# First attention: scores of head s+2 issued in front of head s's turns, its maximum in front of head s's copy, turned tiles in three banks in rotation

**Trace summary.** How to read it: one execution, slowest core, us unless ns; L and a number is a source line. 1 busy time by engine, 2 the same in 40 slices (tenths; PEclk the granted TensorE clock), 3 DMA queues, 4 the chain that set the end, 5 groups by cost and what they waited for, 6 DMA issues and landing times. The chain is left out here.

```text
span 2747.3 us, 38398 instructions
## 1 busy us (share of the span) xinstructions
PE 2618.1 (95%) x15152; PEld 2168.3 (79%) x15152; DVE 1725.2 (63%) x2664; ACT 1056.8 (38%) x2005; POOL 827.5 (30%) x570
## 2 busy tenths in 40 slices
PE   7999999999999999999989989999999999989998
PEld 5789888878866798888878768866587888868886
DVE  5302575777544513775765554958847777699997
ACT  4201233666623301234656334268624222233331
POOL 0000100234541001101326410036213666566664
PEclk9999999999999999999999999999999999999999
DMA  7322222136565313321255431100300444544441
GB/s 286 107 82 80 81 77 81 48 84 214 186 230 200 111 64 85 90 89 53 67 187 182 158 122 48 41 16 1 146 12 31 164 146 150 187 163 136 145 155 68
DMA packets 184322, 314.12 MB, mean 114 GB/s; under 512 B 29283, under 2 KB 110869, under 8 KB 178897
## 3 DMA queue, kind: packets, MB, share of 16 engines
q1 hardware_dynamic: 162416, 296.33, 32.3%
q10 hardware_dynamic: 21728, 15.35, 1.8%
HBM read 235.47 MB, written 70.92 MB: 112 GB/s over the span
## 5 line engine op out<-in xcount | busy, mean ns | idle before, releaser
L1100 PE MATMUL ps<-xn_hi_sb,ft_hi_sb 128*128 128x512 f32 (+1 forms) x720 | 264.0, 367 | 1.6 <-DVE ft_lo_sb L1585 1.6
L1101 PE MATMUL ps<-xn_lo_sb,ft_hi_sb 128*128 128x512 f32 (+1 forms) x720 | 263.2, 366 | 0.0
L1102 PE MATMUL ps<-xn_hi_sb,ft_lo_sb 128*128 128x512 f32 (+1 forms) x720 | 263.1, 365 | 0.0
L1008 PE MATMUL ps<-tm_hi_sb,xn_hi_sb 128*128 128x512 f32 (+2 forms) x576 | 203.9, 354 | 12.4 <-DVE tm_lo_sb L1451 6.3
L1009 PE MATMUL ps<-tm_lo_sb,xn_hi_sb 128*128 128x512 f32 (+2 forms) x576 | 201.4, 350 | 0.0
L1010 PE MATMUL ps<-tm_hi_sb,xn_lo_sb 128*128 128x512 f32 (+2 forms) x576 | 201.4, 350 | 0.0
L1100 PEld LDWEIGHTS ps<-xn_hi_sb,ft_hi_sb 128*128 128x128 f32 x720 | 137.0, 190 | 23.7 <-DVE ft_lo_sb L1585 2.0
L1102 PEld LDWEIGHTS ps<-xn_hi_sb,ft_lo_sb 128*128 128x128 f32 x720 | 136.7, 190 | 21.9
L1101 PEld LDWEIGHTS ps<-xn_lo_sb,ft_hi_sb 128*128 128x128 f32 x720 | 136.9, 190 | 21.6
L2402 POOL TENSOR_TENSOR arena_sb<-arena_sb 128x1024 f32<-128x1024 f32 x10 | 25.7, 2573 | 416.0 <-ACT arena_sb L2117 416.0
L2198 ACT ACTIVATE arena_sb<-ps,neg_max_sb 128x640 f32<-128x640 f32 (+1 forms) x144 | 109.3, 759 | 102.7 <-DVE neg_max_sb L1752 98.2
(11 more groups left out here) (532 smaller groups left out, 7507.6 us busy)
## 6 DMA issues: line engine op xcount, KB each, us to landing
arena_sb<-in_w_ft SPq DMA_DIRECT2D x44, 512.0 KB, 3.5
arena_sb<-mqk_dram SPq DMA_DIRECT2D x36, 512.0 KB, 3.8
hq_dram<-h_part_sb SPq DMA_DIRECT2D x14, 1280.0 KB, 4.9
arena_sb<-x_dram SPq DMA_DIRECT2D x33, 512.0 KB, 6.8
d_raw_sb<-in_w_down SPq DMA_DIRECT2D x16, 1024.0 KB, 5.8
xn_raw_sb<-hq_dram SPq DMA_DIRECT2D x30, 512.0 KB, 3.7
u_raw_sb<-in_w_up SPq DMA_DIRECT2D x16, 768.0 KB, 4.2
xq_raw_sb<-hq_dram SPq DMA_DIRECT2D x23, 512.0 KB, 3.6
```

Of the source, the lines that this page charges most:

```text
L1008: pe.matmul(at, hi, tm_hi[b][:, k, :], start=k == 0, stop=False)
L1100: pe.matmul(to, hi, xn_hi_flat[:, k, at:at + size], start=k == 0, stop=False)
L1101: pe.matmul(to, hi, xn_lo_flat[:, k, at:at + size], start=False, stop=False)
L1102: mm = pe.matmul(to, lo, xn_hi_flat[:, k, at:at + size], start=False, stop=k == KT - 1)
```

**Old kernel.**

| what | value |
|---|---|
| median of three runs | 2746.44 us |
| the profiled execution's own time | 2749.07 us |
| its span | 2747.3 us |
| busy: TensorE matmuls | 2618.1 us (95%) |
| busy: VectorE | 1725.2 us (63%) |
| busy: ScalarE | 1056.8 us (38%) |
| TensorE busy from 520 to 540 us (windowed blocks, layer 0) | 19.81 of 20.00 us |
| TensorE busy from 600 to 620 us (end of the windowed blocks, context blocks) | 17.30 of 20.00 us |
| idle of TensorE just before the matmuls of line 1157 (turns), all 672 | 13.9 us, of which 8.6 us ended by the exponential of line 2198 |

**Task.**

```python
def window_ctx_attention(q, k, v, kc, vc, sink):        # T=1024, 8 heads, dh=64, BLOCK=128
    ...
    s_win = jnp.einsum('bnqhgd,bnkhd->bhgnqk', qb, kw).astype(jnp.float32) * scale   # 384 keys
    ...
    s_ctx = jnp.einsum('bnqhgd,bchd->bhgnqc', qb, kc).astype(jnp.float32) * scale    # 256 keys
    ...
    p = jax.nn.softmax(jnp.concatenate([s_win, s_ctx, s_sink], axis=-1), axis=-1)
    ...
    out = (jnp.einsum('bhgnqk,bnkhd->bnqhgd', p_win, vw)
           + jnp.einsum('bhgnqc,bchd->bnqhgd', p_ctx, vc))
```

**Change tried.** TensorE issues the scores of head s+2 before the turns of head s, with a wait of their own for the exponential of head s. VectorE takes the maximum of head s+2 before it copies the turned tiles of head s. In windowed blocks the two groups of turned tiles of a head (half 0, copied by VectorE, and half 1, copied by ScalarE) go to banks 4, 5, 7 in rotation, so that half 0 waits for ScalarE's copy of head s-2 and half 1 for VectorE's copy of head s-1; in context blocks the banks and waits are as before.

```diff
+            def turned_at(s, half, n_win):
+                bank = (4, 5, 7)[(2 * s + half) % 3] if n_win else 4 + half
+                return ps[:, bank, 0:turned(n_win)[half] * P]
+
+            def turned_free(s, half, n_win):
+                return (s, s) if not n_win else (s, 0) if half else (0, s - 1)
...
                         q = q_hl[u][g][:, j, :]
+                        if not isinstance(s, int) or s >= 2:
+                            pe.wait_ge(a_e[l], s - 1)
...
                     def turn(s, h, n_win):
                         pe.wait_ge(a_e[l], s + 1)
                         n = 0
-                        for bank, tiles, copied, done in zip((4, 5), turned(n_win), (a_t_dve, a_t_act), (a_t, a_t2)):
-                            if not isinstance(s, int) or s > 0:
-                                pe.wait_ge(copied[l], s)
+                        for half, tiles, done in zip(range(2), turned(n_win), (a_t, a_t2)):
+                            by_dve, by_act = turned_free(s, half, n_win)
+                            if by_dve > 0:
+                                pe.wait_ge(a_t_dve[l], by_dve)
+                            if by_act > 0:
+                                pe.wait_ge(a_t_act[l], by_act)
...
                         for h in range(HEADS):
-                            turn(s0 + h, h, n_win)
                             if h + 2 < HEADS:
                                 scores(s0 + h + 2, b, u, h + 2, n_win)
                             elif next_win is not None:
                                 scores(s0 + h + 2, b + 1, 1 - u, h + 2 - HEADS, next_win)
+                            turn(s0 + h, h, n_win)
                             if h == 1 and later:
                                 values(b - 1, 3, 0 if isinstance(b, int) and b > NX else WIN)
...
                         for h in range(HEADS):
-                            dve.wait_ge(a_t[l], s0 + h + 1)
-                            n = turned(n_win)[0]
-                            dve.tensor_copy(prob_t[...], ps[:, 4, ...]).then_inc(a_t_dve[l], 1)
-                            if h == 2 and later:
-                                gate_out(b - 1, 1 - u)
                             if h + 2 < HEADS:
                                 head_max(s0 + h + 2, u, h + 2, n_win)
                             elif next_win is not None:
                                 head_max(s0 + h + 2, 1 - u, h + 2 - HEADS, next_win)
+                            dve.wait_ge(a_t[l], s0 + h + 1)
+                            n = turned(n_win)[0]
+                            dve.tensor_copy(prob_t[...], turned_at(s0 + h, 0, n_win)...).then_inc(a_t_dve[l], 1)
+                            if h == 2 and later:
+                                gate_out(b - 1, 1 - u)
```

More of the change, by code:

```diff
@@ L1152, in turn @@
                         n = 0
-                        for bank, tiles, copied, done in zip((4, 5), turned(n_win), (a_t_dve, a_t_act), (a_t, a_t2)):
-                            if not isinstance(s, int) or s > 0:
-                                pe.wait_ge(copied[l], s)
+                        for half, tiles, done in zip(range(2), turned(n_win), (a_t, a_t2)):
[4 more added lines that the diff above has]
+                                pe.wait_ge(a_t_act[l], by_act)
                             for at in range(tiles):
-                                mm = pe.transpose(ps[:, bank, at * P:(at + 1) * P], prob[h % 2][:, n * P:(n + 1) * P], ident[:, :])
+                                mm = pe.transpose(turned_at(s, half, n_win)[:, at * P:(at + 1) * P], prob[h % 2][:, n * P:(n + 1) * P], ident[:, :])
                                 n += 1
@@ L1782, in query_block @@
                         for h in range(HEADS):
-                            dve.wait_ge(a_t[l], s0 + h + 1)
-                            n = turned(n_win)[0]
-                            dve.tensor_copy(prob_t[h // 2 % 2][h % 2][:, 0:n, :], ps[:, 4, 0:n * P].rearrange("p (n q) -> p n q", n=n))\
-                                .then_inc(a_t_dve[l], 1)
-                            if h == 2 and later:
-                                gate_out(b - 1, 1 - u)
                             if h + 2 < HEADS:
@@ L1792, in query_block @@
                                 head_max(s0 + h + 2, 1 - u, h + 2 - HEADS, next_win)
+                            dve.wait_ge(a_t[l], s0 + h + 1)
+                            n = turned(n_win)[0]
+                            dve.tensor_copy(prob_t[h // 2 % 2][h % 2][:, 0:n, :], turned_at(s0 + h, 0, n_win).rearrange("p (n q) -> p n q", n=n))\
+                                .then_inc(a_t_dve[l], 1)
+                            if h == 2 and later:
+                                gate_out(b - 1, 1 - u)
                             if h == HEADS - 2:
@@ L2205, in query_block @@
                             m, n = turned(n_win)
-                            act.activation(prob_t[h // 2 % 2][h % 2][:, m:m + n, :], ps[:, 5, 0:n * P].rearrange("p (n q) -> p n q", n=n), ACT.Copy)\
+                            act.activation(prob_t[h // 2 % 2][h % 2][:, m:m + n, :], turned_at(s0 + h, 1, n_win).rearrange("p (n q) -> p n q", n=n), ACT.Copy)\
                                 .then_inc(a_t_act[l], 1)
```

**Predicted.** The prediction took TensorE as the bound in windowed blocks, busy 19.81 of 20 us. Its terms, 17 + 5 - 10 = +12 us, gave a forecast of 2758 us, range 2742 to 2768.

**After the run.** New time over old: 1.0037, so close to no change.

| | before | changed |
|---|---|---|
| median, us (9 runs each) | 2746.95 (2743.52 to 2753.03) | 2757.50 (2753.77 to 2769.86) |
| ratio, 95% interval | 1 | 1.0037 (1.0026 to 1.0048): 10.2 us slower, 7 to 13 |
| profiled execution: own time; span | 2749.07; 2747.3 | 2756.20; 2754.4 |
| attention of layer 0, first scores to last spreading of the inverse | 158.2 | 163.8 |
| attention of layer 1, the same | 135.0 | 140.6 |

The two attentions take 5.6 us more each, 11.2 us together, and the measured loss is 10.2 us (7 to 13). The two profiled executions themselves differ by 7.1 us only: the stretch between the attentions (634.6 to 1268.1 us before, 640.8 to 1269.6 after), whose code the change leaves alone, is 4.7 us shorter in the second. The granted clock differs a little in it, for example 0.93 from 700 to 800 us before and 0.95 from 706 to 806 after.

What follows compares the result with a forecast made beforehand.

Steps and rivals of the forecast that it cites:

- TensorE is the bound, and only a new wait counts: Windowed blocks: TensorE busy 19.81 of 20 us, so earlier scores give back little; a new TensorE wait decides.
- ceiling for the gain: Both layers: the whole idle time before turns, 13.9 us, limits what earlier scores can give back.
- The wait for the copy, 0.26 us in 64 pairs, 17 us: Windowed pairs: second half of the next head's turns waits for VectorE's copy, 0.26 us per pair, 17 us.
- 0.14 us from the copy's end to the matmul: Windowed turns: TensorE sees the end of VectorE's copy about 0.14 us late.
- The wait for the gating product, 0.3 us in 16 blocks, 5 us: Windowed blocks: TensorE waits before the values for the gating product, now behind the copy, 0.3 us in 16 blocks, 5 us.
- Given back, 10 us: Attention, both layers: mostly vanished exponential waits and a shorter context loop return some 10 of 13.9 us.
- The waits for exponentials: Ahead of turns: these mostly vanish because scores start a turn earlier; part of the 10 us given back.
- +12: Whole kernel: net loss of 12 us, summed as 17 + 5 - 10.
- The context blocks' loop gets shorter: Context blocks: the new order shortens their loop, counted within the 10 us given back, no size of its own.
- The other side, the copy in time after all, 2736 us: Windowed blocks: earlier maximum lets the copy arrive in time, only the 10 us gain stays; faster by over 0.2%: chance 0.13.

Runs made afterwards that it cites:

- the first four experiments: Changed kernel with VectorE's copy before the maximum (1.0003); VectorE's tiles alternating banks 4 and 7, ScalarE's in 5 (0.9995); no rotation (1.0071); alternating banks, gating product first (0.9978).
- the kernel with two banks: Changed kernel without the rotation, half 0 in bank 4 and half 1 in bank 5, new orders kept: 2770.06 us, 1.0071 of before.

**Why the prediction was right.**

The prediction was 2758 us, 2742 to 2768, against 2746.44 us before, as a sum of +17, +5 and -10 us. Measured were 2757.50 us against 2746.95.

**The main cause.** VectorE takes the maximum of head s+2 before it copies head s, so that copy ends 1.60 us after the turns' start, and the second half of the next head's turns, which goes into the same PSUM bank, waits for it, once for each pair of windowed heads: 0.19 to 0.26 us in 57 of the 64 pairs, 17.1 us in all 64. The attentions of the two layers took 11.2 us more, the kernel 10.2 us. With the order of every engine left as changed, but the banks dealt so that no turns wait for the copy of the head just before, the loss vanished: 0.9995 of the time before (0.9979 to 1.0011) against 1.0037 (1.0026 to 1.0048) for the change. Without the rotation the wait doubled to 0.50 us and the time rose to 1.0071 (1.0049 to 1.0093). With only VectorE's order put back it was 1.0003 (0.9980 to 1.0026).

Here the new tiles overwrite the very columns that the copy reads. That other columns of the bank would not have helped is told by the Trainium skill, "PSUM — Partial Sum Buffer", section "PSUM bank collisions raise a hardware error": two engines may not be in the same bank and group of 32 partitions at once, reads included, whatever the columns. No run here shows such a collision; all keep the engines apart.

**TensorE is the bound, and only a new wait counts.** Right. The prediction held that an earlier start of scores gives little where TensorE is busy 19.81 of 20 us. A pair of heads took 3.92 us, one operation of TensorE after the other, and takes 4.19 us with the same operations. Its ceiling for the gain, 13.9 us idle before turns, came from the matmul row, which hides short waits; the weight loads' row has 34.7 us there, but counts gaps under which matmuls still run. Neither is a bound.

**The wait for the copy, 0.26 us in 64 pairs, 17 us.** Right. The copy was put at 1.59 us after the turns' start and measured at 1.60; the wait is 0.25 us, the pair is 0.27 us longer, and 64 times 0.27 is 17 us. Its 0.14 us from the copy's end to the matmul fits too: the load began 0.05 us after the copy's end, and a group's first matmul starts 0.10 us behind its load (522.93 and 523.03). The wait could be worked out beforehand because maximum and copy already stood one after the other in the old trace, if for different heads.

**The wait for the gating product, 0.3 us in 16 blocks, 5 us.** The wait is there, 0.29 us, 4.3 us in 15 blocks. As a cost it is too large: 0.17 us of gap stand before the other values too, and a pair with the wait is only 0.12 us longer, at most some 2 us in all. It depends on the first wait: with the first gone, by banks dealt otherwise, it grew to about 0.52 us, 7.3 us in 15 blocks, and only with the product put before the maximum did it vanish (0.9978 of the time before). So the two waits do not simply add: curing the first alone took the ratio from 1.0037 to 0.9995, 11.5 us, and not 17.

**Given back, 10 us.** The size is nearly right by luck. The changed kernel has some 17 + 2 = 19 us of new waits, and its attentions take 11.2 us more, so 8 us net came back. Most of this is in the windowed blocks, as an estimate 10 us: their scores, first to last, take 2.2 us longer in layer 0 (129.7 to 131.9) and 5.8 us in layer 1 (126.4 to 132.2), and one more group of turns (0.71 us) now stands behind the last scores of each layer. The waits for exponentials did go, as forecast: ahead of the turns' loads they fell from 10.1 to 1.1 us, with 1.0 us now ahead of the scores' loads. What else made up the 8 us is not accounted for row by row. The context blocks took back a part of it. A part of the gain in layer 0 is the clock and not the change: from 477 to 500 us the granted clock was 0.93 in the profile before and 1.00 in the one after. So +12 came from 17 + 5 - 10, where the traces have about 17 + 2 - 8: the second and third terms were both too large, and their errors cancel.

**The context blocks' loop gets shorter.** This step failed. From the last windowed scores to the end of layer 0's attention the time rose from 28.5 to 31.9 us. A pair of context heads takes 2.48 us (values at 623.53 and 626.01) where it took 2.10 (619.74 and 621.84), both at a granted clock of 1.00. The turns of a context head wait 0.38 to 0.63 us for the copy of the head before, which also stands behind a maximum there; the argument of the windowed blocks had simply not been applied to them. Putting the old orders back in the context blocks alone brought back 0.9 us of the 3.4 and a time whose interval overlaps (1.0025, 1.0010 to 1.0039), and 0.6 us of that was the clock; with the old orders the turns waited for exponentials instead, up to 1.01 us. So this cause is seen in the trace but not shown to be the whole. Of the 3.4 us, 1.7 us is a lower granted clock at the end of the stretch and 0.7 us the turns that now stand behind the last windowed scores.

**The other side, the copy in time after all, 2736 us.** It did not come: VectorE's maximum waits for scores in each pair (1.00 us in the one shown), so it starts at the same distance from the turns, 0.20 us, and the wait stood in 57 of 64 pairs at 0.19 to 0.26 us.

**What to carry to other kernels.**

When one engine's order is turned round, look at the operation that was pushed back and ask who waits for its end, not only at the one that was brought forward. Here the copy behind the maximum came 0.25 us too late for TensorE; reckon both ends against the start of the next user, from durations that the old trace already has. Buffers in rotation should be dealt so that each reuse waits for the reader that finishes earliest: three banks dealt one way only halved the wait (0.50 to 0.25 us), dealt another way they removed it. With the banks dealt so and the gating product before the maximum, the same new orders ended at 0.9978 (0.9963 to 0.9993) of the time before: the order was not bad in itself. And read TensorE's short stalls at its weight loads, since a pause inside a group of matmuls is counted as busy; but what a weight load waits is lost only as far as the pair or block gets longer.

**What the runs showed of the hardware that was not expected.**

- The matmul rows of TensorE hide short waits: 15152 matmuls in both kernels, 2618.1 us busy before and 2626.2 us after. Ahead of the turns of the changed kernel the matmul row shows 8.0 us of idle time, 6.5 us of it ended by VectorE's copy, where the weight loads' row shows 24.3 us, 16.4 of it ended by the copy.
- Executions of the kernel before spread from 2744.73 to 2766.93 us beside the first four experiments (26 runs), those of the kernel with two banks from 2769.11 to 2774.39 us (5 runs). In layer 0 the softmax's inverse, which goes through DRAM, came late in three profiles: scores' weight loads stood 2.9 us for the queries behind it with the banks dealt otherwise, 3.8 us with the gating product put first as well, 3.4 us with VectorE's order put back, and the block was 4.0 to 5.9 us longer than those before it. It was in time in the profiles before and after the change. That its landing makes the spread is argued, not shown.
- TensorE's granted clock fell to 0.50 from 636 to 642 us, at the end of layer 0's attention in the changed kernel, right behind a wait of 1.29 us, and 16 matmuls of 128 columns took 1.98 us instead of 1.09. In the kernel before a wait of 1.59 us some 4.6 us earlier in the span had no such fall behind it.
